# A copied v table in two halves, each with the dense activations of two tiles beside its rows

## What was changed

The table becomes two copies of v, each 16384 rows of 1280 floats: h of an even tile (128), v (1024), h of an odd tile (128). The first serves tiles 4 and 5, the second tiles 6 and 7. A call of tiles 4 to 7 fetches 1024 to 1152 floats of a row where it fetched 1056 to 1280, and the ring that it lands in has 14 slots for these tiles where it had 12. `copy_values` issues 64 DMAs of 2 MB: 14 behind weights 1, ahead of the line stores, then 13, 13, 12 and 12 behind weights 2 to 5. Each block of h leaves in two DMAs with pieces of 512 B where it was one with pieces of 1 KB. The wait for the copies moves from the end of `project` to the first gather of tile 4.

```diff
-VH = D + 4 * P
-V_AT = 2 * P
+VH = D + 2 * P
+V_AT = P
...
+        COPY_AT = [14, 27, 40, 52, 64]
...
                     for i in range(first, last):
-                        part = slice(i * n, (i + 1) * n)
-                        sp.dma_start(t["expert_vh"][part, V_AT:V_AT + D], t["expert_uv"][part, D:2 * D]).then_inc(v_copied, 16)
+                        part, at = slice(i // 2 * n, (i // 2 + 1) * n), i % 2 * N_EXP
+                        sp.dma_start(t["expert_vh"][at + part.start:at + part.stop, V_AT:V_AT + D],
+                                     t["expert_uv"][part, D:2 * D]).then_inc(v_copied, 16)
...
                 weights(1)
+                copy_values(0, COPY_AT[0])
                 for c in range(N_LINE):
                     sp.wait_ge(line_ready, c + 1)
...
                 for c in range(2, len(CHUNKS)):
                     weights(c)
-                    copy_values(8 * (c - 2), 8 * (c - 1))
+                    copy_values(COPY_AT[c - 2], COPY_AT[c - 1])
                 few_loads(sp)
                 few_stores(sp)
-                sp.wait_ge(v_copied, 16 * COPIES)
                 sp.wait_ge(fan_out, 16 * HD)
...
-    SMALL = VH - P * 2
+    SMALL = VH - P
...
     def row_of(k, j):
-        at = k - FULL
-        if at < 2:
-            return at * P + j * SUB, V_AT + D
-        return V_AT, V_AT + D + (at - 2) * P + (j + 1) * SUB
+        if (k - FULL) % 2 == 0:
+            return j * SUB, V_AT + D
+        return V_AT, V_AT + D + (j + 1) * SUB
+
+    def copy_of(k):
+
+        return (k - FULL) // 2 * N_EXP * VH
...
-            dst = bass.AP(t["expert_vh"].tensor, b * P * VH, [[VH, P], [V_AT + D, 2], [1, V_AT]])
-            sp.dma_start(dst, h_buf[b % 2].rearrange("p (a q) -> p a q", q=V_AT)).then_inc(h_out[b % 2], 16)
+            for n in range(2):
+                dst = bass.AP(t["expert_vh"].tensor, (n * N_EXP + b * P) * VH, [[VH, P], [V_AT + D, 2], [1, V_AT]])
+                src = h_buf[b % 2][:, 2 * n * P:2 * (n + 1) * P].rearrange("p (a q) -> p a q", q=V_AT)
+                sp.dma_start(dst, src).then_inc(h_out[b % 2], 16)
...
                         if c == FIRST_CALL[FULL]:
+                            pool.wait_ge(v_copied, 16 * 2 * COPIES)
                             for n in range(2):
-                                pool.wait_ge(h_out[n], 16 * BLOCKS // 2)
+                                pool.wait_ge(h_out[n], 32 * BLOCKS // 2)
...
                             pool.indirect_dma_start(ring_flat[:, at:at + end - first], None, t["expert_vh"], index,
-                                                    element_offset=first).then_inc(came[slot], 16)
+                                                    element_offset=copy_of(k) + first).then_inc(came[slot], 16)
...
-    "mix": (NT * P, D), "h2": ((PT - 1) * P, D), "park": (2 * DEC, D), "expert_vh": (N_EXP, VH),
+    "mix": (NT * P, D), "h2": ((PT - 1) * P, D), "park": (2 * DEC, D), "expert_vh": (2 * N_EXP, VH),
```

More of the change, by code:

```diff
@@ L122, in root, with project @@
     return act.activation(out, ssq, ACT.Sqrt, scale=1.0 / n, bias=eps)
-def project(nc, t, mid):
+def project(nc, t, mid, v_copied):
     ALL = SEQ + DEC
@@ L280, in project @@
         conv_new, conv_old = st.sem("conv_new"), st.sem("conv_old")
-        v_copied = st.sem("v_copied")
         w_all = t["w_in"].rearrange("(k p) n -> p k n", p=P)
@@ L1617, in attend, with experts @@
         st.end_pass()
-def experts(nc, t):
+def experts(nc, t, v_copied):
     RING = 8
@@ L1681, in experts @@
         st = Stage(nc, ctx, "ex")
+        st.sems["v_copied"] = v_copied
         wo = st.sb("wo", [P, KT, D])
@@ L1833, in h_row @@
             first, end = row_of(k, j)
-            at = PLACES[c][1] + (0 if k - FULL < 2 else end - first - SUB)
+            at = PLACES[c][1] + (0 if (k - FULL) % 2 == 0 else end - first - SUB)
             return ring_flat[:, at:at + SUB]
@@ L2173, in dense_scalar @@
                 if b >= 2:
-                    act.wait_ge(h_out[b % 2], 16 * (b // 2))
+                    act.wait_ge(h_out[b % 2], 32 * (b // 2))
                 act.activation(h_buf[b % 2], pt[b % 2][:], ACT.Gelu).then_inc(h_taken, 1)
@@ L2863, in _ @@
                 for n in range(2):
-                    sp.wait_ge(h_out[n], 16 * BLOCKS // 2)
+                    sp.wait_ge(h_out[n], 32 * BLOCKS // 2)
                 sp.wait_ge(parked, 32)
@@ L3130, in program @@
 def program(nc, t):
[L3131 to L3136, removed]
+    with ExitStack() as outer:
+        v_copied = Stage(nc, outer, "all").sem("v_copied")
+        with ExitStack() as ctx:
+            held = Stage(nc, ctx, "md")
+            mid = {"qT": held.sb("qT", [P, HD, SEQ]), "kT": held.sb("kT", [P, HD, SEQ]), "few_T": held.sb("few_T", [P, 2, P])}
+            project(nc, t, mid, v_copied)
+            attend(nc, t, mid)
+        experts(nc, t, v_copied)
 def _constants(np):
```

## The computation

```python
def one(xt):                                   # a block of 128 tokens
    q = (xt @ w_query).reshape(blk, PEER_HEADS, 2, D_KEY // 2)
    s = jnp.einsum('thcd,cnd->thcn', q, sub_keys).astype(jnp.float32)
    ...                                        # top 16 of 16384 experts in each of 8 heads: idx, sc
    g = jax.nn.softmax(sc, axis=-1)
    u = expert_u[idx]
    act = jax.nn.gelu(jnp.einsum('thkd,td->thk', u, xt).astype(jnp.float32), approximate=False)
    vv = expert_v[idx]
    return jnp.einsum('thk,thkd->td', (g * act).astype(vv.dtype), vv)
```

## Baseline

| | us |
|---|---|
| median of 3 runs | 3463.93 (3460.24 to 3463.95) |
| span of the profiled execution | 3452.5 |
| TensorE busy | 2869.3 (83%) |
| VectorE busy | 1708.3 (49%) |
| GpSimd busy | 1193.7 (35%) |
| ScalarE busy | 876.0 (25%) |

### One profiled run, no edit

The page is one execution under the profiler, slowest core; times in us unless marked ns, Lnnn a source line. Parts: engine busy times, 40 slices in busy tenths (PEclk is TensorE's granted clock), DMA queues, the critical chain, the costliest instruction groups (busy, mean ns, idle before and its releaser), DMA issues. The chain is left out here.

```text
span 3452.5 us, 35720 instructions
## 1 busy us (share of the span) xinstructions
PE 2869.3 (83%) x11604; PEld 1082.2 (31%) x11604; DVE 1708.3 (49%) x4812; ACT 876.0 (25%) x2510; POOL 1193.7 (35%) x1243
## 2 busy tenths in 40 slices
PE   8999967869667569999999999999656676757985
PEld 3455533436222213333333333333101010102322
DVE  5335345535878735554355544456547263632235
ACT  2222215423342422224222242222410000012214
POOL 0000013311333333333332333333356576755552
PEclk9999978989878779999999999999768595957996
DMA  3499738954999999999999999999999999999997
GB/s 106 121 334 341 231 122 329 364 216 178 372 362 384 374 390 386 371 393 422 401 379 372 383 422 398 381 373 379 413 420 418 418 416 414 407 413 357 418 368 321
DMA packets 294500, 1214.07 MB, mean 352 GB/s; under 512 B 33893, under 2 KB 73530, under 8 KB 224338
## 3 DMA queue, kind: packets, MB, share of 16 engines
q0 software_dynamic: 165008, 917.14, 66.5%
q1 hardware_dynamic: 124010, 286.33, 23.2%
q10 hardware_dynamic: 5296, 8.32, 0.7%
HBM read 1150.20 MB, written 133.10 MB: 372 GB/s over the span
## 5 line engine op out<-in xcount | busy, mean ns | idle before, releaser
L2904 POOL DMA_INDIRECT ex_ring<-in_expert_uv,ex_idx_cur x512 | 567.7, 1109 | 1218.9 <-PE ex_acc L3093 1036.2
L3019 DVE CUSTOM_DVE_ANT_0 ex_ring<-ex_ring,ex_rows 128x1024 f32<-128x1024 f32 x544 | 664.2, 1223 | 638.2 <-DMA ex_ring<-in_expert_uv,ex_idx_cur 599.3
L2158 PE MATMUL ex_pt<-ex_wo 128*128 128x512 f32 x2048 | 914.6, 596 | 0.0
L3093 PE MATMUL ex_acc<-ex_ring,ex_diag 128*32 128x512 f32 x4096 | 648.2, 714 | 276.3 <-DVE ex_diag L3026 173.2
L2908 POOL DMA_INDIRECT ex_ring<-mid_expert_vh,ex_idx_cur x512 | 491.0, 959 | 307.0 <-PE ex_acc L3093 205.1
L2158 PEld LDWEIGHTS ex_pt<-ex_wo 128*128 128x128 f32 x2048 | 382.9, 190 | 517.7 <-issue 517.7
L3026 DVE SCALAR_TENSOR_TENSOR ex_diag<-ex_ring,ex_gate_cur,ex_pick_row 128x32 f32<-128x32 f32 x512 | 127.3, 251 | 454.9 <-DMA ex_ring<-mid_expert_vh,ex_idx_cur 376.3
L3093 PEld LDWEIGHTS ex_acc<-ex_ring,ex_diag 128*32 128x32 f32 x4096 | 89.4, 116 | 765.6 <-DVE ex_diag L3026 398.1
L2175 ACT ACTIVATE ex_wo<-ex_pt 128x512 f32<-128x512 f32 x128 | 76.5, 597 | 795.3 <-PE ex_pt L2158 710.4
L349 PE MATMUL pj_bank<-pj_aT,pj_wbuf 128*128 128x512 f32 x512 | 226.7, 598 | 5.1 <-DVE pj_aT L546 5.1
L2946 ACT ACTIVATE ex_act_out<-ex_dots 128x2 f32<-128x2 f32 x272 | 54.1, 199 | 400.3 <-DVE ex_dots L3019 399.7
(11 more groups left out here) (451 smaller groups left out, 2789.8 us busy)
## 6 DMA issues: line engine op xcount, KB each, us to landing
mid_expert_vh<-in_expert_uv SPq DMA_DIRECT2D x32, 2048.0 KB
ex_wo<-in_uT SPq DMA_DIRECT2D x128, 512.0 KB, 8.5
mid_expert_vh<-ex_wo SPq DMA_DIRECT2D x128, 256.0 KB, 11.6
at_ring<-in_cache_kT SPq DMA_DIRECT2D x64, 256.0 KB, 7.5
at_ring<-in_cache_kT POOLq DMA_DIRECT2D x64, 256.0 KB, 6.2
at_ring<-in_cache_v SPq DMA_DIRECT2D x64, 256.0 KB, 8.5
at_ring<-in_cache_v POOLq DMA_DIRECT2D x64, 256.0 KB, 6.3
pj_wbuf<-in_w_in SPq DMA_DIRECT2D x6, 2048.0 KB, 19.2
```

The source lines that it names most:

```text
L2158: mm = pe.matmul(pt[b % 2][:], block_buf[b % 3][:, c, :], mT4[:, c, :], start=(c == 0), stop=(c == KT - 1))
L2904: pool.indirect_dma_start(ring_flat[:, at:at + 2 * D], None, t["expert_uv"], index).then_inc(came[slot], 16)
L3019: dve.tensor_tensor_reduce(out=u, in0=u, in1=rows[:, j, :], scale=1.0, scalar=0.0, op0=ALU.mult, op1=ALU.add, accum_out=dots[:, f % HALVES ...
L3093: mm = pe.matmul(acc[n][quarter(j), :], diag[:, q % HALVES, p, :], value_row(c)[:, n * 512:(n + 1) * 512], start=False, stop=last <= 2, ti ...
```

## Measured

The kernel now needs 4.0% more time.

The kernel became slower: 3596.78 us (median, 3594.0 to 3606.02) against 3462.81 us, a ratio of 1.0402 with a 95% interval from 1.0388 to 1.0415, so 134 us more. The span of the profiled execution went from 3452.5 to 3592.8 us.

What follows compares the result with a forecast made beforehand. The prediction took full DMA engines to bound the gathers of tiles 4 to 7, and SyncE's in-order queue to delay the projection. It summed 3464 - 33 + 14 + 95 = 3540 us, range 3440 to 3605.

Steps and rivals of the forecast that it cites:

- the path: In the projection: copies in SyncE's in-order queue delay line stores and sample loads, so VectorE and then TensorE wait.
- The gathers: Tiles 4 to 7, DMA engines full: shorter rows save 22 us in tile 4 and half in tile 7, 33 us in all.
- The stores of h in pieces of 512 B instead of 1 KB: h stores beside a full DMA: 32768 more pieces cost 14 us over 16 engines.
- 6.5 ns a packet: Estimated fixed DMA time for each extra packet of the h stores, the basis of the 14 us.
- two queue lines: Profile rows of two DMA queues, solved for a fixed time and a time per byte, giving about 6.5 ns a packet.
- A stall of VectorE from about 60 to about 120 us behind 14 copies: In the projection: 14 copies (29 MB, 85 us) ahead of the line stores stall VectorE, and TensorE waits for it.
- I take the projection to end 95 us later (70 to 135): Projection: the stall delays the later copies, which end near 500 to 540 us with sample loads behind them; 95 us more.
- The strongest way to the other side: Projection: line stores slip past copies, which end before sample loads are wanted; only gather gain stays, about 3440 us; faster 0.26.

Runs made afterwards that it cites:

- one copy: The changed kernel with the copying of the kernel before: 32 copies of 2 MB, none ahead of the line stores; 3440.37 us, ratio 0.9947 to the kernel before.

## Afterwards

### Why the prediction was right, and which term was too small

The prediction said slower: 3540 us, range 3440 to 3605. The kernel took 3596.78 us, 57 us over the forecast and 8 us inside the upper end.

The main cause of the 134 us: SyncE issues its DMAs in order and, once a few are on their way, is held in the issue of each 2 MB copy for about as long as a copy takes (5.7 to 6.8 us on average in each of the five groups). 32 more copies in its stream push what stands behind them, the stores of the bias line and the loads for the sample tokens, on which VectorE and then TensorE wait. With the copying of the kernel before put back, and all else of the change kept, the kernel took 3440.37 us; with the added copies 3596.78 us.

By the marks of the two traces, after less before, the profiled spans add up: the projection ends 161.0 us later (652.07 against 491.09); the attention stage, up to the first load of the expert stage (906.76 against 747.98), takes 2.2 us less; from there to the first gather of tile 4 it takes 5.5 us more; tiles 4 to 7 take 24.4 us less; the rest 0.4 more. Together 140.3, which is 3592.8 - 3452.5. (The medians, of several executions, differ by 134.)

So the direction and the path were right, and one term was too small. The range held in part by luck: with the upper bound that the prediction gave the projection (135 us) its own sum comes to 3580 us, under the measured time, and the two smaller misses, of 9 and 8 us, cancelled.

- **The gathers, predicted 33 us less: 24 less.** The prediction gave tile 4, whose rows shrink from 1232 to 1104 floats on average (1056 to 1152 a call; none takes as few as 1024), 22 us, and tile 7 half of that, 11, since TensorE was 95% busy in a stretch of it. Tile 4 took 174.7 us instead of 195.0, 20 less, so the mechanism held there. Tile 7 took 232.1 instead of 235.0, 3 less: the half was too much. Its mean rate of DMA fell from 388 to 358 GB/s while TensorE was busy for 213 of the 232 us, and VectorE's waits for gathers fell from 95 to 27 us, so the gathers no longer set its pace. The ring grew from 12 to 14 slots in all four tiles; tiles 5 and 6, whose rows kept their length, took 1.6 us less and 0.4 us more, so the gain of tile 4 is that of the shorter rows.
- **The stores of h in pieces of 512 B instead of 1 KB, predicted 14 us more: 6 more in the changed kernel,** and 16 in the run with the copying of before, counted from the first gather of tile 0 to the first of tile 4 (1711.3 us before, 1717.7 in the changed kernel and 1727.3 in that run; the other three runs lie between 5 and 10 more). No run changes the pieces alone, so the term is not known closer than that. (The prediction's 6.5 ns a packet comes out of its two queue lines for a stretch of 900 us, and gives 13 us; the lines cover 1000 us, and the same sum then gives 7.2 ns and 15 us.) The price of a packet was borne out: in 1000 us with 28986 more packets the second queue's share rose by 1.3 points of 16 engines, which is 7.2 ns each (an estimate). The Trainium skill ("DMA: Bandwidth & Descriptors", Specifications) puts the smallest piece that still runs at line rate at 512 B. The trace does not speak against it: the DMA engines moved 390 GB/s in the 1000 us of dense activations before and 389 after, though only about 28 of the 389 MB (214 stores of 128 KB) went in such pieces.
- **A stall of VectorE from about 60 to about 120 us behind 14 copies: right.** VectorE stood idle from 73 to 123 us, 50.7 us, and TensorE for 46.4 us behind it; the 14 copies alone added 48.6 us to the kernel. One detail was otherwise: the line stores did not stand in the queue behind the copies, they had not been issued; SyncE itself was held until 101.58 us.
- **"I take the projection to end 95 us later (70 to 135)": the term that was too small. It measured 161.** The last copy was issued where the prediction put the end of the copies, near 534 us (it said 500 to 540). What was wrong is the point from which it counted: it set that end against 400 us, from where the DMA engines were slack before, and took 95, a little under the difference of 100 to 140. The path runs through the first sample load, issued at 385.12 us before and at 533.99 after, 149 us later, and the chain from there to the end of the stage took 118 us instead of 106. Moving the sample loads ahead of the last 12 copies gave 70 us back with the same bytes in the same stage, and the DMA engines full for as long (368 us, 364 in the changed kernel), so it is what stands behind the copies that costs, and not their bytes alone.
- **The strongest way to the other side, in which the line stores slip past the copies and the time falls to 3440 us, was not what happened.** As the price of the change without the stall it came near: with the copying of before the kernel took 3440.37 us, 17 less than the kernel before beside it. That the figures agree to the last digit is chance.

What the extra copies cost in parts, by when the attention stage begins: 492 us with one copy, 545 with 14 early copies added, 652 with all 64. So 53 us are the line stores and 107 the 18 further copies ahead of the sample loads, 6.0 us each, about the whole time of a copy. The first part is not free for the taking: with the 14 early copies moved behind the line stores the kernel took 3650.63 us in a single execution, since the idle stretch ahead of them was lost and the last copy ended later.

The Trainium skill ("DMA: Bandwidth & Descriptors", Issuing engines are not separate DMA queues) says that the time a sequencer needs to initiate a DMA is usually small beside the DMA itself. The trace agrees for the first two copies, which left in 1.50 us together; behind them SyncE was held, and all 14 copies of 2 MB took it 79.68 us.

Not tried: the added copies from another engine's queue, and copies set singly between the line stores. So no run tells whether a store that SyncE could have issued in time would still have waited behind the copies.

### What to carry to other kernels

Before work is put into an idle stretch of the DMA engines, read the stream of the engine that will issue it: find what stands behind the new DMAs, who waits for that, and count the delay from the moment at which it was issued before. Bytes that fit into a hole can still cost time: 14 copies that did cost 49 us. Large transfers that nobody needs soon belong behind every small load that somebody waits for: 12 copies moved so gave 70 us.

### What the runs showed of the hardware

SyncE could run ahead of its copies only by a little. Eight copies issued at 333.31 us in the kernel before took 37.13 us, and eight at 139.35 us, behind the stores that spread the bias line and a 2 MB weight load, 53.05 us. In the changed kernel the first two copies left in 1.50 us together, the later groups of 12 or 13 took 6.1 to 6.8 us a copy on average, and a copy landed 28.8 us (median) after its issue. So some four or five copies were on their way at a time (an estimate: 28.8 us at 6.1 to 6.8 us each), and further ones held SyncE. What sets that depth was not tried.

The granted clock of TensorE was 0.50, its lower level of 1.2 GHz, in the stretch from 500 to 550 us in which it did nothing. TensorE began again at 570.2 us, and from 573.6 us on the clock was 1.00; in the changed kernel:

```profile
570.20:573.60 3.40, 3.39 (x4) 1.50 (x5) 3.37 (x3) 0.00 (x0) 0.00 (x0) 0.50 0.00 0
573.60:600.00 26.40, 26.40 (x84) 12.07 (x83) 5.23 (x19) 6.05 (x10) 2.16 (x4) 1.00 0.11 41
```

So only 3.4 us of work right behind the long wait ran at the lower level, and the clock is no part of the loss worth counting there.
